# Scoring the 768-key tile in the projection, and turning the last head groups behind the first output steps

### Which function is being tuned?

```python
def index_scores(qi, wi, ki, q_pos, k_pos):           # 16 heads x 64
    dots = jnp.einsum("bthd,bld->bthl", qi, ki)
    s = jnp.einsum("bth,bthl->btl", wi, jax.nn.relu(dots))
    return jnp.where(k_pos[None, None, :] <= q_pos[None, :, None], s, -jnp.inf)

# per block of 128 queries, topk = 256
sc = index_scores(qib, wib, ki, tb, k_pos)
_, idx = lax.top_k(sc, topk)
out = sparse_attend(qb, take_rows(k, idx), take_rows(v, idx), idx <= tb[None, :, None])
...
p = split_proj(rmsnorm(x, norm_in) @ w_in)
mix = jnp.concatenate([attn * jax.nn.silu(p["z_attn"]),
                       p["b"] * conv * jax.nn.silu(p["z_conv"])], axis=-1)
return x + mix @ w_out
```

### What does the change do?

The tile of 768 keys (`TORD` value 2) moves from the last place to place 4, and its 12 scoring items into the projection, so that 66 items stand there: 48 at two to a group over 24 groups, then 18 over the next 20. The searches of tiles up to place 4 are spread over the projection's units, and what doesn't fit follows it. The scores of the 768-key tile get a place in memory that tile 3's scratch row uses too, so ScalarE's copy of them waits for the second mask. The last tile of the list is now that of 1280 keys (10 attention items), not that of 768 keys (6). The last two head groups are turned after the first and second step of the output projection, not ahead of it.

```diff
-    IS4, IS5, IS6, IS7 = [R2.sb([128, n], F32) for n in (2048, 1792, 1280, 768)]
-    NB3, NB4, NB5, NB6, NB7 = [R2.sb([128, n], BF16) for n in (1536, 2048, 1792, 1280, 768)]
+    IS5, IS6, IS7 = [R2.sb([128, n], F32) for n in (2048, 1792, 1280)]
+    NB3, NB4, NB5, NB6, NB7 = [R2.sb([128, n], BF16) for n in (1536, 768, 2048, 1792, 1280)]
...
+    IS4 = alloc_at(o_xs + 7168, [128, 768], F32)
...
-    TORD = (0, 1, 3, 5, 7, 6, 4, 2)
+    TORD = (0, 1, 3, 5, 2, 7, 6, 4)
...
-    ITEMS += head_items(1) + head_items(2) + head_items(3)
+    ITEMS += head_items(1) + head_items(2) + head_items(3) + head_items(4)
     n_tail_items = len(ITEMS)
-    for hp, sps in ((4, (0, 1, 2)), (5, (3,)), (6, (4,)), (7, (5,)), (None, (6, 7))):
+    for hp, sps in ((5, (0, 1, 2)), (6, (3, 4)), (7, (5,)), (None, (6, 7))):
...
-        if i_ < n_tail_items - n_ahead:
-            pos_ = i_ * (4 * (len(groups) - 10 - n_tail)) // (n_tail_items - n_ahead)
+        n_first = 16 * 3 * 2 // 2
+        if i_ < n_first:
+            pos_ = i_ * 4 * 24 // n_first
         else:
-            pos_ = 4 * (len(groups) - 10 - n_tail) + 32 * (i_ - n_tail_items + n_ahead) // n_ahead
+            pos_ = 4 * 24 + (4 * (len(groups) - 2 - n_tail) - 4 * 24) * (i_ - n_first) // (n_tail_items - n_first)
...
-    for p_ in range(1, 4):
+    for p_ in range(1, 5):
...
-        if p_ < 3:
-            search_pieces.append((0, "mask", p_, 0, 1.0))
+        search_pieces.append((0, "mask", p_, 0, 1.0))
...
+    for u_ in range(len(units)):
+        search_at[u_] = [pc_ for pc_ in search_at[u_] if pc_[:2] not in (("mask", 3), ("mask", 4))]
+    left_over = [pc_ for pc_ in left_over if pc_[0] != "mask"]
...
-            for i in range(len(ITEMS) - LAG, len(ITEMS)):
-                turn(i)
+            last_turns = [i for i in range(len(ITEMS) - LAG, len(ITEMS)) if ends_group(ITEMS[i])]
...
+                if j < len(last_turns):
+                    turn(last_turns[j])
...
-            bisect_mask(3)
-            for p in range(4, 8):
+                if (p, k) == (3, KBIS - 1):
+                    bisect_mask(3)
+            if not any(pc_[1] == 3 for pc_ in left_over):
+                bisect_mask(3)
+            bisect_mask(4)
+            for p in range(5, 8):
                 bisect_open(p)
...
                 p, k0, ncol, has_mask = idx_chunks[n]
+                if p == 4:
+                    ac.wait_ge(s_nb, 2)
```

More of the change, by code:

```diff
@@ L402, in build_program @@
         done = 0
-        if hp == 4:
+        if hp == 5:
             ITEMS += hs[:6]
@@ L524, in build_program @@
     pool_loads.append((n_tail, 2, 0))
-    for p_ in (3, 4):
+    for p_ in (3, 4, 5):
         last_ = max(i_ for i_, it_ in enumerate(ITEMS) if it_[0] == "heads" and it_[1] < 16 * chunk_base[p_ - 1])
@@ L825, in _ @@
                 if p == 0:
-                    diag(5)
-                if p == 3 or p == 4:
-                    diag(p + 3)
+                    diag(6)
+                if p == 3:
+                    diag(7)
                 if p == 6:
                     g.wait_ge(s_hs, 2 * len(idx_chunks))
-                    g.wait_ge(s_nb, 3)
+                    g.wait_ge(s_nb, 4)
                     load_wo(1)
@@ L1490, in bisect_step @@
                     chain(v.tensor_scalar(out=bis[:, 8:9], in0=bis[:, 8:9], scalar1=-0.5, scalar2=None, op0=ALU.add))
-                    chain(v.scalar_tensor_tensor(out=bis[:, 9:10], in0=bis[:, 8:9], scalar=Wt[:, k:k + 1], in1=bis[:, 6:7],
+                    t_ = 10 + p % 2 if p in (3, 4) else 9
+                    chain(v.scalar_tensor_tensor(out=bis[:, t_:t_ + 1], in0=bis[:, 8:9], scalar=Wt[:, k:k + 1], in1=bis[:, 6:7],
                                                  op0=ALU.mult, op1=ALU.add))
@@ L1495, in bisect_mask @@
                 nk = 256 * (TORD[p] + 1)
-                v.tensor_scalar(out=NBm[p][:, 0:nk], in0=IS[p][:, 0:nk], scalar1=bis[:, 9:10], scalar2=NEG, op0=ALU.is_lt,
+                t_ = 10 + p % 2 if p in (3, 4) else 9
+                v.tensor_scalar(out=NBm[p][:, 0:nk], in0=IS[p][:, 0:nk], scalar1=bis[:, t_:t_ + 1], scalar2=NEG, op0=ALU.is_lt,
                                 op1=ALU.mult)._wait_ge(s_b, n_b[0]).then_inc(s_nb, 1)
```

### What does the profiler show before the change?

How to read it: one execution, slowest core, us unless ns; L and a number is a source line. 1 busy time by engine, 2 the same in 40 slices (tenths; PEclk the granted TensorE clock), 3 DMA queues, 4 the chain that set the end, 5 groups by cost and what they waited for, 6 DMA issues and landing times.

```text
span 975.7 us, 19242 instructions; the slowest of 8 cores (971.6 to 975.7 us)
## 1 busy us (share of the span) xinstructions
PE 876.3 (90%) x6810; PEld 498.9 (51%) x6878; DVE 528.7 (54%) x1379; ACT 506.2 (52%) x926; POOL 160.5 (16%) x273
## 2 busy tenths in 40 slices
PE   5589899999999999999999999877778886599998
PEld 2355554455566677676655555433334444344444
DVE  3388832278845433534533776890898899111211
ACT  2487832245549997100145554388899896400000
POOL 2046640011111111222000000022101111200000
PEclk9799999999999999999999999999899999799999
DMA  9969439963127879699542340040000001975443
GB/s 212 285 203 209 136 60 150 152 111 64 24 44 121 145 125 153 116 165 160 89 78 45 55 77 1 7 82 1 1 1 1 1 1 33 178 190 157 138 148 111
DMA packets 28734, 98.31 MB, mean 101 GB/s; under 512 B 7257, under 2 KB 9313, under 8 KB 22881
## 3 DMA queue, kind: packets, MB, share of 16 engines
q0 software_dynamic: 9792, 59.05, 36.5%
q1 hardware_dynamic: 18850, 38.02, 12.7%
HBM read 145.22 MB, written 10.81 MB: 160 GB/s over the span
## 4 chain that ended last, share of the span: by engine, by line
PE 72%; ACT 11%; DVE 7%; DMA 5%; issue 4%; POOL 1%; ACTq 0%; DVEq 0%; POOLq 0%; SPq 0%
PE psum L1039 28%; PE psum L898 13%; PE psum L1212 11%; DVE t L1482 4%; DMA t<-w_kv 3%; ACT t L1795 3%; PE psum L874 3%; ACT t L1797 3%; PE psum L948 3%; PE psum L963 2%; DMA ki_own<-t 2%; PE psum L1110 1%; PE psum L965 1%; PE psum L927 1%; PE psum L1002 1%
## 5 line engine op out<-in xcount | busy, mean ns | idle before, releaser
L1039 PE MATMUL psum<-t,t 128*128 128x384 bf16 (+1 forms) x1920 | 301.7, 312 | 0.0
L1039 PEld LDWEIGHTS psum<-t,t 128*128 128x128 bf16 x1920 | 181.6, 98 | 99.8 <-issue 14.0
L1795 ACT ACTIVATE t<-psum 128x1024 bf16<-128x1024 f32 x140 | 140.5, 1027 | 55.3 <-PE psum L948 43.9
L1482 DVE TENSOR_SCALAR_CACHE_REDUCE t<-t,t 128x512 bf16<-128x512 f32 (+6 forms) x98 | 151.4, 1545 | 3.0
L898 PE MATMUL psum<-t,t 128*128 128x512 bf16 x560 | 127.7, 379 | 0.8
L1212 PE MATMUL psum<-t,t 128*128 128x512 bf16 x500 | 111.4, 383 | 0.9 <-issue 0.2
L1797 ACT ACTIVATE t<-psum 128x1024 bf16<-128x1024 f32 x72 | 73.6, 1023 | 28.3 <-PE psum L965 28.2
L1646 DVE TENSOR_TENSOR t<-psum,t 128x512 f32<-128x512 f32 (+1 forms) x36 | 22.8, 634 | 117.2 <-PE psum L1212 107.4
L898 PEld LDWEIGHTS psum<-t,t 128*128 128x128 bf16 x576 | 54.4, 98 | 59.7
L963 PE MATMUL psum<-t,t 128*128 128x512 bf16 x144 | 56.3, 391 | 29.6 <-DVE t L1496 10.7
L1212 PEld LDWEIGHTS psum<-t,t 128*128 128x128 bf16 x512 | 50.4, 99 | 60.8 <-issue 2.2
(11 more groups left out here) (211 smaller groups left out, 1130.8 us busy)
## 6 DMA issues: line engine op xcount, KB each, us to landing
t<-w_f POOLq DMA_DIRECT2D x20, 1024.0 KB, 10.7
t<-xall SPq DMA_DIRECT2D x17, 1024.0 KB, 17.4
t<-w_q POOLq DMA_DIRECT2D x4, 2048.0 KB, 17.8
t<-w_out POOLq DMA_DIRECT2D x4, 2048.0 KB, 19.5
t<-xall SPq DMA_DIRECT2D x32, 256.0 KB, 4.1
y_own<-t SPq DMA_DIRECT2D x32, 256.0 KB, 2.6
t<-w_kv POOLq DMA_DIRECT2D x4, 592.0 KB, 22.1
v_own<-t SPq DMA_DIRECT2D x8, 128.0 KB, 5.3
```

The lines of the kernel that those rows point to most:

```text
L1039: ins = pe.matmul(ps[bk][:, 0:nn], lhsT=Wf[l % NF][:, kt, sub * 128:(sub + 1) * 128], rhs=xnT_own[:, kt, c0:c0 + nn], start=kt == 0, stop= ...
L1482: chain(v.tensor_scalar(out=jb[:, 0:nk], in0=IS[p][:, 0:nk], scalar1=bis[:, 6:7], scalar2=None, op0=ALU.is_ge, op1=ALU.add, accum_out=bis[ ...
L1795: ac.activation(out=Rh[ORD[i] % 5], in_=PP[i % 2], func=AF.Relu)._wait_ge(s_qk, ORD[i] + 1).then_inc(s_rl, 1)
```

### How long did it take before?

| | us |
|---|---|
| median of 3 timed runs | 978.4 |
| the profiled execution | 977.41 |
| its span on the slowest core | 975.7 |
| TensorE busy | 876.3 |
| VectorE busy | 528.7 |
| ScalarE busy | 506.2 |

### What was predicted before the run?

Bounds in turn: TensorE and ScalarE item pace to 777 us, VectorE's 1280- and 768-key searches to 833.41, then last items and turns to 854.63. 5 + 7.5 + 5.5 - 24.6 - 6.6 = -13.2 us: 965 us, 8 in 10 within 957 to 973.

### Did it help?

Change in run time: -1.1%.

The changed kernel takes 967.5 us (median of 4 runs, 966.2 to 968.6) against 978.2 us; the ratio is 0.9892, 95% interval 0.9875 to 0.9909, so it is 1.1% faster. Its profiled execution took 968.55 us. In some executions two to six of the cores had a lower granted clock and ended 20 us or more later than the others; the ratios leave these executions out, the medians don't, and where all executions of an experiment had such cores, the other cores are compared.

What follows compares the result with a forecast made beforehand.

Steps and rivals of the forecast that it cites:

- another, which the forecast had wrong the other way: Output projection: the two turns' transposes stay and move into it, predicted +1.2 us.
- -6.6 us for it: Between last P·V product and output projection: the two last turns leave the path, but their transposes stay, -6.6 us.
- +5 in the projection: Projection: the 768-key tile's twelve scoring items move in at 0.4 us each, so it ends 5 us later.
- +7.5 until the last search opens: Behind the projection: last search needs scores 122 items on, not 116; six more at 1.26 us each, +7.5 us.
- +5.5 for a longer last tile: After the last mask: ten attention items, not six; four more at about 1.4 us each, +5.5 us.
- -24.6 for the search that leaves the chain: VectorE's chain from 808.81 to 833.41 us: the 768-key search is taken out, -24.6 us.
- The way by which the change could have lost time: Projection: ScalarE waits for a late mask, TensorE stalls, later searches slip; 20 us gives 985 us; over 2% slower: 0.04.

### Why was the prediction right, and which terms were off?

The forecast was 965 us, within 957 to 973, and the kernel takes 967.5 us against 978.2, 1.1% faster. The direction, the range and the list of terms held. One term was sized too small by 3.8 us, and another, which the forecast had wrong the other way, took 2 us of that back; that part of the nearness is luck.

**What carries the gain.** The main cause of the measured gain is that the last two head groups are turned behind the first output steps. Done alone in the kernel before, this gave a ratio of 0.9923, 7.5 us of the 10.6. Before, TensorE had 7.8 us with little but two turns between its last P·V product (846.86 us) and the first output step (854.63 us), as ScalarE and GpSimd had to normalize and copy in between. After, the step starts with no gap (845.37 us, last product until 845.53). The forecast booked -6.6 us for it: the 7.8 us, less 1.2 for the two transposes, which stay. The gap went as forecast (-7.6 us in the mean of the cores), but the output projection, with the transposes in it, got 0.9 us shorter and not 1.2 longer. Each of the two transposes takes 0.44 us there, and the first 3 us of the stage no longer run at a granted clock of 0.50, which gives back about 1.5 us (rows at the end). The forecast had no term for that.

It had booked as much, -6.6 us, for the move of the 768-key tile: +5 in the projection, +7.5 until the last search opens, +5.5 for a longer last tile, and -24.6 for the search that leaves the chain. Done alone, the move gave a ratio of 0.9972, or 2.7 us.

**What holds of the move.** The twelve scoring items cost the projection 5.1 us (mean of the cores), as forecast; TensorE stayed busy for all of the 50 us from 540 to 590. The added search is mostly left over at the projection's end and costs nothing there: its mask is written at 674.5 us, and VectorE then idles 17.4 us before the scores of the 2048-key tile are there at 691.9. From the opening of the 1280-key search to the last mask it is 24.3 us less than before (mean), and from that mask to the last product, with ten attention items in place of six, 5.0 us more; 24.6 and 5.5 had been forecast.

**The term that was too small** is that the 1280-key search opens 7.5 us later, for six items more ahead of its scores at 1.26 us each, the mean of the 116 items that stood there before. The stretch from the first item behind the projection to that opening grew from 146.1 to 156.2 us on the slowest cores, and by 11.3 us in the mean. The six are attention items and close two head groups. An Exp takes ScalarE 1.02 us, and a closed group four small activations more, 0.60 + 0.21 + 0.20 + 0.59 = 1.6 us: 6 x 1.02 + 2 x 1.6 = 9.3 us. ScalarE, the busiest engine of the stretch at 88%, was busy 137.8 us there in place of 129.1, 8.7 us more. TensorE was busy 121.0 us in place of 110.9, 10.1 us more, and idle for 35.2 us in both. Either fits, and no run here tells which of the two engines sets the price of these items. That the items, and not VectorE's searches, set the openings is shown by two runs. With 5 of the 14 halvings of the 2048-key search left out, VectorE had 14.5 us less to do and the kernel took 968.0 us, no less than the 967.5 with the whole search. With 16 attention items put behind the last scores, the last search opened at 777.5 us in place of 790.7 on the same core, and the kernel's ratio to the kernel before was 0.9782 in place of 0.9892. How the 11.3 us split between the Exps, the closings, TensorE's matmuls and the waits of the two engines for each other was not tried.

In the Trainium skill, the page "ScalarE: Activation LUTs", section "What ACT_TABLE_LOAD costs", puts an activation with immediate scale and bias at 186 ns + 0.833 ns an element, 1.04 us for 1024 of them, by which six Exps would be 6.2 us, an estimate. The rows agree, at 1.02 us each.

**Why a search of 24.6 us is worth so little.** In the kernel before, the searches of 1280 and 768 keys stood in the chain of waits from 777 to 833 us one after the other. But TensorE had other tiles' items to do under them and waited 9.3 us for the last mask. With 13 of the 14 halvings of that last search left out of the kernel before, 19.5 us of VectorE's time, the cores at a mean granted clock of 0.979 or more took 959.7 us on average, where such cores of the kernel before, at 0.972 or more, took 971.6: 11.9 us less. After the move the last search is the longer one, of 1280 keys (31.8 us on most cores, 33.1 on the slowest), it opens later for the items ahead of its scores, and TensorE waits 13.8 us for its mask. So the move put the tile's work where it is cheap, and left TensorE a longer wait than it had. With 5 halvings of this last search left out, 10.2 us, the changed kernel took 956.2 us, by the ratios 9.5 us less: there nearly each microsecond still counts.

The way by which the change could have lost time, ScalarE waiting inside the projection for a late mask, didn't come about: among ScalarE's waits from 440 us on there is none for a mask. (The mask in question is that of the 1024-key tile: the copied scores of the 768-key tile lie over a part of that tile's scores.)

### What carries over to other kernels?

A task taken out of the chain that ended last is worth about the waiting that it causes on the engine with the most work, and not its own length: here that wait was 9.3 us of a search of 24.6, and 13 of its 14 halvings left out gave 11.9. Read that wait before booking the task's length, and then ask which task is last afterwards and what covers it. Items that stand ahead of a chain's start in a shared list delay it by what these items cost, closings of groups included, and not at the list's mean pace: six of them cost 10.1 us on the slowest cores, where the mean pace gave 7.5. A drain between two stages, here 7.8 us of handing results from engine to engine, can be cheaper to hide than a search of three times its length: put it behind the first steps of the next stage that don't need it.

### What did the runs show of the hardware?

TensorE pays for a wait once more after it. In the changed kernel the granted clock is 1.00 from 794 to 813 us, and 0.63 from 813 to 828 us, where TensorE waits 13.8 us for the last mask. Behind that wait, the matmuls of 512 columns start 0.42 us apart, and from 830.6 us on 0.22 us apart (timeline of TensorE, changed kernel):

```profile
828.19 0.63 PE L967 MATMUL psum<-t,t 128*128 128x512 bf16 x1 [0.22 <-issue]
828.61 0.63 PE L969 MATMUL psum<-t,t 128*128 128x512 bf16 x1
...
830.59 0.38 PE L967 MATMUL psum<-t,t 128*128 128x512 bf16 x1
830.81 0.38 PE L969 MATMUL psum<-t,t 128*128 128x512 bf16 x1
```

These are the two levels of 1.2 and 2.4 GHz: the Trainium skill, "TensorE: Matmul & The Clock Gate", section "Wait — 56ns, not 53.3ns?", states 426.7 and 215.7 ns from start to start for 512 columns, and the rows agree. In the kernel before, TensorE ran at the lower level from 833.5 to about 837 us behind its 9.3 us wait, which is half of 3.5 us lost. With that wait taken away the cores gained 11.9 us, not 9.3; the lower level accounts for about 1.8 us of the difference, an estimate from these rows. The stage from the opening of the 1280-key search to the last P·V product became 11.3 us shorter, and 9.3 + 1.8 us are 11.1 of these.

The drain ahead of the output projection cost the same way. Busy time around the first output step, the kernel before from 854.6 us, then the changed kernel from 845.4 us (columns as above; the granted clock is the third number from the end):

```profile
854.60:857.60 3.00, 2.97 (x7) 1.06 (x7) 0.00 (x0) 0.44 (x1) 1.15 (x1) 0.50 0.94 141
```

```profile
845.40:849.00 3.60, 3.55 (x20) 1.76 (x19) 0.00 (x0) 1.01 (x3) 0.52 (x1) 1.00 0.90 118
```

Behind the drain of 7.8 us the first output step starts at the lower level, without it at the higher.
